# A hybrid scan and attention backbone: decay rows spread by DMA and masked on GpSimd; the second attention's value products on all 128 columns

### What is the reference?

```python
def _ssd_scan(x, dt, a, bm, cm, init_state):
...
    a_cum = jnp.cumsum(a_dt, axis=-1)
    tri = jnp.tril(jnp.ones((L, L), bool))
    decay = jnp.exp(jnp.where(tri, a_cum[..., :, None] - a_cum[..., None, :], -jnp.inf))
    cb = jnp.einsum('bclgn,bcsgn->bgcls', cc, bc)
    y_diag = jnp.einsum('bgjcls,bcsgjp->bclgjp', cb[:, :, None] * decay, xd)
...
def _attend(q, k, v):
    s = jnp.einsum('bqkgd,bskd->bkgqs', q, k).astype(jnp.float32) * (q.shape[-1] ** -0.5)
    p = jax.nn.softmax(s, axis=-1).astype(v.dtype)
    return jnp.einsum('bkgqs,bskd->bqkgd', p, v)
```

### What does the change do?

The row of one head and direction is no longer spread by TensorE. The conv stage stores both row tiles to DRAM; a DMA then reads one row into all 128 partitions of a decay buffer, of which there are eight, each used by one unit (head and direction) in turn and given free by the head's product. GpSimd adds the mask in place, ScalarE takes the exponential in place from SBUF. The selecting matrix, the split rows and the bf16 masks are gone. In the second attention each value product has a head's values doubled over all 128 columns and writes 128 rows of PSUM; heads go one after the other, and VectorE takes one head's output every second step, after the normalising.

```diff
@@ -166,11 +166,6 @@
         def _(dve):
             dve.memset(pad, 0.0).then_inc(zeroed, 1)
             dve.wait_ge(const_in, 16)
-            dve.tensor_copy(k.identb.bitcast(BF16), k.ident)
-            negb = k.negb.bitcast(BF16).rearrange("p (g t l) -> p g t l", g=2, t=NT)
-            for g, col in enumerate((C_NEGF, C_NEGB)):
-                for t in range(NT):
-                    dve.tensor_copy(negb[:, g, t, :], k.const[:, col:col + P])
 
 
 def modulation_stage(k, load_stream):
@@ -580,10 +575,12 @@
     v["conv"] = part(2 * CONV_W).rearrange("p (s n) -> p s n", s=2)
     v["btok"] = part(NT * 256).rearrange("p (t n) -> p t n", t=NT)
     sel_at = at
-    v["sel"] = part(16 * P)[0:SEL_ROWS, :]
+    spare_at = at
+    part(16 * P)
     cb_at = at
-    v["cb"] = part(2 * TOK).rearrange("p (g n) -> p g n", g=2)
-    v["decay"] = part(4 * TOK).rearrange("p (s d n) -> p s d n", s=2, d=2)
+    v["cb"] = k.rw[:, 0:2 * TOK].rearrange("p (g n) -> p g n", g=2)
+    part(2 * TOK)
+    later = part(4 * TOK)
     v["xd"] = part(4 * NT * HD).rearrange("p (s d t n) -> p s d t n", s=2, d=2, t=NT)
     sc = rest[:, cb_at:cb_at + 6 * D]
     v["diag"] = sc[:, 0:6 * 5 * P].rearrange("p (c w n) -> p c w n", c=6, w=5)
@@ -609,9 +606,10 @@
     v["rowf"] = small(TOK)[0:16, :]
     v["rowb"] = small(TOK)[0:16, :]
 
-    stacked = k.overlay("cum_parts", k.misc_at + at2, 2 * TOK, F32R)[0:SEL_ROWS, :]
-    v["row_parts"] = [stacked[:, d * TOK:(d + 1) * TOK] for d in range(2)]
-    v["sel_r"] = k.overlay("sel_r", rest_at + sel_at, 16 * P, F32R)[0:SEL_ROWS, :]
+    v["decay"] = [rest[:, spare_at + s * TOK:spare_at + (s + 1) * TOK] for s in range(2)]
+    v["decay"] += [m[:, at2 + s * TOK:at2 + (s + 1) * TOK] for s in range(2)]
+    v["decay"] += [later[:, s * TOK:(s + 1) * TOK] for s in range(4)]
+    v["cum_in"] = [k.nc.alloc_semaphore(f"cum_in{s}") for s in range(len(v["decay"]))]
     return v
 
 
@@ -626,6 +624,14 @@
     return Product(k, "xbc", groups, v["ring"], lambda which, eng, j, ps, link: copy_out(which, eng, dsts[j], ps))
 
 
+def load_cum(k, v, sp, u):
+
+
+    s = u % len(v["decay"])
+    row = u % 2 * HEADS + u // 2
+    sp.dma_start(v["decay"][s], k.cums[row:row + 1, :].to_broadcast([P, TOK])).then_inc(v["cum_in"][s], 16)
+
+
 def conv_stage(k, v):
 
 
@@ -634,7 +640,7 @@
 
     nc, io = k.nc, k.io
     par_in, par_T, par_ok = k.sem("conv_par_in"), k.sem("conv_par_T"), k.sem("conv_par_ready")
-    bc_in, sel_in = k.sem("ssd_bc_in"), k.sem("sel_in")
+    bc_in, cum_out = k.sem("ssd_bc_in"), k.sem("cum_rows_out")
     padded, conved, silued, chain = k.sem("pads_zeroed"), k.sem("conved"), k.sem("silued"), k.sem("conv_chain")
     diag_ok, pe_conved, pe_silued = k.sem("tap_diagonals"), k.sem("conved_on_pe"), k.sem("silued_from_pe")
     turned, copied = k.sem("xs_turned"), k.sem("xs_copied")
@@ -666,7 +672,12 @@
             sp.dma_start(dtb_b, io["ssm_dt_bias"].rearrange("a d h -> a (d h)").to_broadcast([P, 32]))\
                 .then_inc(bc_in, 16)
             sp.dma_start(v["bc"][:, 64:80], io["ssm_D"].to_broadcast([P, 16])).then_inc(bc_in, 16)
-            sp.dma_start(v["sel"], io["sel"]).then_inc(sel_in, 16)
+            sp.wait_ge(cum_rows, 1)
+            for d, row in enumerate((v["rowf"], v["rowb"])):
+                sp.dma_start(k.cums[d * HEADS:(d + 1) * HEADS, :], row).then_inc(cum_out, 16)
+            sp.wait_ge(cum_out, 32)
+            for u in range(4):
+                load_cum(k, v, sp, u)
 
         @block.gpsimd
         def _(pool):
@@ -724,14 +735,6 @@
                     dve.tensor_copy(v["rowf"][:, 512:TOK], k.ps[0:16, 5, 0:256])
                     dve.tensor_copy(v["rowb"][:, 0:512], k.ps[0:16, 6, :])
                     dve.tensor_copy(v["rowb"][:, 512:TOK], k.ps[0:16, 7, 0:256]).then_inc(cum_rows, 1)
-                    dve.wait_ge(cum_rows, 1)
-                    dve.wait_ge(sel_in, 16)
-                    for parts, row in zip(v["row_parts"], (v["rowf"], v["rowb"])):
-                        link(dve.tensor_scalar(parts, v["sel"][:, 0:TOK], 0.0, None, ALU.mult))
-                        link(dve.tensor_copy(parts[0:16, :], row))
-                        link(dve.tensor_tensor(parts[32:48, :], row, parts[0:16, :].bitcast(F32), ALU.subtract))
-
-                    dve.tensor_copy(v["sel_r"], v["sel"])
                 if c == 4:
 
                     dve.wait_ge(cum_T, 1)
@@ -830,20 +833,34 @@
 
 def ssd_diagonal_stage(k, v):
 
+
     nc = k.nc
     cb_done, cb_ok = k.sem("cb_prod"), k.sem("cb_copied")
-    bcast, decayed, scaled, xd_ok = k.sem("cum_bcast"), k.sem("decayed"), k.sem("decay_x_cb"), k.sem("xd_ready")
-    yprod, y_ok, chain = k.sem("ydiag_prod"), k.sem("ydiag_taken"), k.sem("ydiag_chain")
-    raw = v["raw"]
-    negb = k.negb.bitcast(BF16).rearrange("p (g n) -> p g n", g=2)
+    masked, decayed, scaled, xd_ok = k.sem("cum_masked"), k.sem("decayed"), k.sem("decay_x_cb"), k.sem("xd_ready")
+    yprod, y_ok = k.sem("ydiag_prod"), k.sem("ydiag_taken")
+    raw, decay = v["raw"], v["decay"]
     xs4 = v["xs"].rearrange("p t (h n) -> p t h n", n=HD)
     y4 = v["y"].rearrange("p t (h n) -> p t h n", n=HD)
-    NU = 2 * HEADS
-
-    def cum_ps(u):
-        return k.ps[:, 2 * (u % 2):2 * (u % 2) + 2, :].rearrange("p a n -> p (a n)")[:, 0:TOK]
+    NU, NB = 2 * HEADS, len(decay)
 
     with k.stage() as block:
+        k.stage_sems += v["cum_in"]
+
+        @block.sync
+        def _(sp):
+            for u in range(4, NU):
+                if u >= NB:
+                    sp.wait_ge(yprod, (u - NB) // 2 + 1)
+                load_cum(k, v, sp, u)
+
+        @block.gpsimd
+        def _(pool):
+            for u in range(NU):
+                h, d = divmod(u, 2)
+                pool.wait_ge(v["cum_in"][u % NB], 16 * (u // NB + 1))
+                tile = decay[u % NB].rearrange("p (t l) -> p t l", t=NT)
+                mask = k.const[:, (C_NEGF, C_NEGB)[d]:(C_NEGF, C_NEGB)[d] + P].unsqueeze(1).to_broadcast([P, NT, P])
+                pool.tensor_tensor(tile, tile, mask, ALU.add).then_inc(masked, 1)
 
         @block.tensor
         def _(pe):
@@ -853,24 +870,7 @@
                     mm = pe.matmul(k.ps[:, 2 * g + t // LT, (t % LT) * P:(t % LT + 1) * P], raw[:, 8 + g, c],
                                    raw[:, 10 + g, c], start=True, stop=True)
                 mm.then_inc(cb_done, 1)
-            pe.wait_ge(cb_ok, 2)
-
-            def broadcast(u):
-                h, d = divmod(u, 2)
-                if u >= 2:
-                    pe.wait_ge(decayed, u - 1)
-                for bank, (a, b) in enumerate(((0, 512), (512, TOK))):
-                    out = k.ps[:, 2 * (u % 2) + bank, 0:b - a]
-                    pe.matmul(out, v["sel_r"][:, h * P:(h + 1) * P], v["row_parts"][d][:, a:b], start=True, stop=False)
-                    mm = pe.matmul(out, k.identb.bitcast(BF16), negb[:, d, a:b], start=False, stop=True)
-                mm.then_inc(bcast, 1)
-
-            broadcast(0)
-            broadcast(1)
             for h in range(HEADS):
-                if h + 1 < HEADS:
-                    broadcast(2 * h + 2)
-                    broadcast(2 * h + 3)
                 pe.wait_ge(scaled, 2 * h + 2)
                 pe.wait_ge(xd_ok, 2 * h + 2)
                 if h >= 2:
@@ -878,7 +878,7 @@
                 for t in range(NT):
                     for d in range(2):
                         mm = pe.matmul(k.ps[:, 4 + h % 2, t * HD:(t + 1) * HD],
-                                       v["decay"][:, h % 2, d, t * P:(t + 1) * P], v["xd"][:, h % 2, d, t, :],
+                                       decay[(2 * h + d) % NB][:, t * P:(t + 1) * P], v["xd"][:, h % 2, d, t, :],
                                        start=(d == 0), stop=(d == 1))
                 mm.then_inc(yprod, 1)
 
@@ -886,20 +886,18 @@
         def _(act):
             for u in range(NU):
                 h, d = divmod(u, 2)
-                act.wait_ge(bcast, u + 1)
-                if h >= 2:
-                    act.wait_ge(yprod, h - 1)
+                act.wait_ge(masked, u + 1)
                 for t in range(NT):
-                    e = act.activation(v["decay"][:, h % 2, d, t * P:(t + 1) * P], cum_ps(u)[:, t * P:(t + 1) * P],
-                                       ACT.Exp, bias=v["nac"][:, t, 16 * d + h:16 * d + h + 1])
+                    part = decay[u % NB][:, t * P:(t + 1) * P]
+                    e = act.activation(part, part, ACT.Exp, bias=v["nac"][:, t, 16 * d + h:16 * d + h + 1])
                 e.then_inc(decayed, 1)
 
         @block.vector
         def _(dve):
             for g in range(2):
                 dve.wait_ge(cb_done, g + 1)
-                dve.tensor_copy(v["cb"][:, g, :], k.ps[:, 2 * g:2 * g + 2, :].rearrange("p a n -> p (a n)")[:, 0:TOK])\
-                    .then_inc(cb_ok, 1)
+                src = k.ps[:, 2 * g:2 * g + 2, :].rearrange("p a n -> p (a n)")[:, 0:TOK]
+                dve.tensor_copy(v["cb"][:, g, :], src).then_inc(cb_ok, 1)
```

(24 more changed lines are left out.)

### What does the profiler show before the change?

The page is one execution under the profiler, slowest core; times in us unless marked ns, Lnnn a source line. Parts: engine busy times, 40 slices in busy tenths (PEclk is TensorE's granted clock), DMA queues, the critical chain, the costliest instruction groups (busy, mean ns, idle before and its releaser), DMA issues. The chain is left out here.

```text
span 3276.4 us, 31857 instructions
## 1 busy us (share of the span) xinstructions
PE 2650.7 (81%) x12326; PEld 2002.7 (61%) x12334; DVE 1886.8 (58%) x2116; ACT 1542.7 (47%) x1729; POOL 673.1 (21%) x300
## 2 busy tenths in 40 slices
PE   6959899668997778539999998194887379999993
PEld 2349566356885446438888887172335368888882
DVE  6841643723223873438777775627663378777773
ACT  5631232121112652128777775323552067777772
POOL 0000000110001110025454553000000044545441
PEclk9979855889999889559999999595999589999996
DMA  8930000102323111429999995411001379999992
GB/s 300 363 104 9 6 1 1 52 19 71 103 59 71 17 11 58 165 83 383 373 368 371 371 373 205 150 51 39 1 1 41 130 276 371 364 370 366 364 359 97
DMA packets 170679, 566.53 MB, mean 173 GB/s; under 512 B 52739, under 2 KB 67691, under 8 KB 121323
## 3 DMA queue, kind: packets, MB, share of 16 engines
q1 hardware_dynamic: 151455, 543.43, 45.6%
q0 software_dynamic: 19072, 21.05, 1.9%
HBM read 567.01 MB, written 43.53 MB: 186 GB/s over the span
## 5 line engine op out<-in xcount | busy, mean ns | idle before, releaser
L1875 ACT ACTIVATE expert_parts<-expert_raw 128x2048 fp32r<-128x2048 f32 x384 | 732.6, 1921 | 234.2 <-PE ps L1714 149.5
L1774 DVE TENSOR_TENSOR expert_parts<-expert_raw,expert_parts 128x2048 fp32r<-128x2048 f32 x320 | 731.5, 2320 | 97.6 <-ACT expert_parts L1875 97.6
L1714 PE MATMUL ps<-expert_parts,expert_rows_T 128*128 128x512 f32 x3072 | 747.3, 399 | 4.7 <-DVE expert_rows_T L1932 4.7
L1714 PEld LDWEIGHTS ps<-expert_parts,expert_rows_T 128*128 128x128 f32 x3072 | 575.2, 189 | 140.7 <-DVE expert_rows_T L1932 5.5
L1714 PE MATMUL ps<-expert_parts,expert_hidden_T 128*128 128x512 f32 x1536 | 364.8, 393 | 7.5 <-issue 7.5
L1714 PEld LDWEIGHTS ps<-expert_parts,expert_hidden_T 128*128 128x128 f32 x1536 | 291.3, 190 | 70.6 <-issue 7.9
L1774 POOL TENSOR_TENSOR expert_parts<-expert_raw,expert_parts 128x2048 fp32r<-128x2048 f32 x64 | 302.4, 4725 | 22.3 <-ACT expert_parts L1875 20.6
L363 PE MATMUL ps<-const,work 128*128 128x128 f32 x224 | 53.1, 417 | 197.7 <-DVE work L345 101.6
L1736 POOL DMA_INDIRECT pairs<-expert_rows,misc x64 | 98.1, 1533 | 548.6 <-ACT expert_rows L1895 539.7
L1730 POOL DMA_INDIRECT expert_rows<-rows,misc x64 | 179.3, 2801 | 44.6 <-PE ps L1818 33.4
L363 PEld LDWEIGHTS ps<-const,work 128*128 128x128 f32 x224 | 42.8, 219 | 208.2 <-DVE work L345 106.4
(11 more groups left out here) (328 smaller groups left out, 4379.9 us busy)
## 6 DMA issues: line engine op xcount, KB each, us to landing
expert_raw<-in_moe_w_gate_dram SPq DMA_DIRECT2D x128, 1024.0 KB, 6.8
expert_raw<-in_moe_w_up_dram SPq DMA_DIRECT2D x128, 1024.0 KB, 7.5
expert_raw<-in_moe_w_down_dram SPq DMA_DIRECT2D x128, 1024.0 KB, 8.0
mod_raw<-in_w_mod_dram SPq DMA_DIRECT2D x48, 1024.0 KB, 5.7
naqkv_raw<-in_ab_w_in_dram SPq DMA_DIRECT2D x24, 512.0 KB, 3.6
work<-pairs SPq DMA_DIRECT2D x20, 512.0 KB, 8.9
work<-mods SPq DMA_DIRECT2D x16, 512.0 KB, 7.1
xbc_raw<-in_ab_w_in_dram SPq DMA_DIRECT2D x12, 512.0 KB, 4.7
```

What stands on the lines that cost most here:

```text
L1714: mm = pe.matmul(out, stat[a], move[b], start=(first and i == 0), stop=(last and i == 2))
L1774: return eng.tensor_tensor(r["low"][i % SPLIT], r["raw"][i % RAW], r["high"][i % SPLIT].bitcast(F32), ALU.subtract)
L1875: act.activation(r["high"][i % SPLIT], r["raw"][i % RAW], ACT.Copy).then_inc(hi_ok, 1)
```

### How long did it take before?

| what | before |
| --- | --- |
| time, median of three | 3274.51 us (3273.43 to 3278.32) |
| profiled execution: time, span | 3278.15 us, 3276.4 us |
| busy share of the span: PE, DVE, ACT, POOL | 81%, 58%, 47%, 21% |
| scan's diagonal stage: first and last start of the decay times C B^T product (L919, 958 ns each, x32) | 417.8, 552.7 us |
| its last instruction on VectorE (L907) | 561.14 us, 0.62 us long |
| stretch 418 to 556 us: PE, DVE, ACT, POOL busy; granted clock; DMA share | 134.72, 53.56, 51.10, 0.00 us; 0.50; 0.00 |
| one exponential of 128x128 (L893), twelve a head | 377 ns pipelined, 1.66 us for six |
| one scaling of the inputs (L916), two a head; one take (L907) | 551 ns; 614 ns |
| splitting and copying the rows on VectorE in the conv stage (L730 to L734) | 375.82 to 381.3 us |
| mask copies on VectorE at the start (L169, L173) | 4.68 to 6.5 us |
| broadcasts of 512 KB from the modulation rows, issue to landing | 4.5 us (two in the gate stage), 7.1 us (sixteen elsewhere) |
| second attention, 2292 to 2482 us: PE, DVE, ACT busy; granted clock | 152.83, 113.60, 95.86 us; 0.99 |
| its usual step, start of a pair of maxima to the next (2404.51 to 2410.72 us) | 6.2 us |
| its last value products (24 matmul records from 2472.31 us) | 5.1 us |

### What was expected?

The prediction took TensorE to bound the scan's diagonal stage, before and, narrowly, after the change. Gains of 60 us there, 1.5 at the start and 3.5 in the second attention made 65, so 3209 us, range 3192 to 3227.

### What happened to the run time?

Faster: a run takes 1.5% less time than it did.

The changed kernel takes 3225.77 us (median of four, 3223.67 to 3228.18) against 3275.82 us for the kernel before (median of four): a ratio of 0.9847, 95% interval 0.983 to 0.9864, so 50 us faster. The profiled spans differ by the same 50.0 us (3276.4 and 3226.4).

A forecast was written before the change was run, and what follows sets the result against it.

The forecast's parts named there:

- the forecast gain of 60 us: Scan's diagonal stage: sixteen heads end 83 us after a first product at about 418 us, near 501 instead of 561.8.
- TensorE is left with 5.17 us a head, and the clock stays at its low level: Diagonal stage: without broadcasts only head products stay on TensorE, 5.17 us a head, at a granted clock of 0.50.
- VectorE needs 3.6 us a head, GpSimd 3.6, so both keep up with TensorE: Diagonal stage: VectorE's and GpSimd's 3.6 us a head each stay below 5.17, so TensorE still sets the pace, narrowly.
- GpSimd shares ports badly with VectorE: Diagonal stage: port sharing, together with slow DMA broadcasts, takes a head over 9.4 us, about 3285 us; chance of slower 0.02.
- strongest way to slower: Diagonal stage: crawling DMA broadcasts and bad port sharing take a head over 9.4 us, about 3285 us; chance of slower 0.02.
- a DMA that crawls: Diagonal stage: DMA broadcasts take above 13 us a unit's pair, part of the slower case of about 3285 us.
- A mask addition takes 1.4 us, 1.8 contended: GpSimd in the diagonal stage: 768 columns estimated from a 128x1024 add of 1.89 us, giving 3.6 us a head.
- Eight buffers cover the round trip, narrowly: Diagonal stage: four heads (20.7 us) cover DMA 7, masks 3.6, exponential and scaling 3, and product 5.2, about 19.
- ScalarE needs 3.3 us a head: Diagonal stage: ScalarE's work of 3.3 us a head fits within TensorE's 5.17 us.
- Nothing from the conv stage, 1.5 us from the start: Dropping the row splitting (5.5 us of VectorE) saves about nothing, as TensorE ends that stage; mask copies save 1.5 us.
- The second attention gains 3.5 us: Second attention: taking heads singly removes the longer step seven times, 7 us; the tail grows by about 3.5 net.
- serial full-width products fit into TensorE's wait: Second attention: the serial pair, 0.85 us more, fits a gap of about 1 us awaiting ScalarE's copy of turned probabilities.

### Why was the prediction right in direction and too high in size?

The forecast was 3209 us, from a gain of 65 us; the kernel takes 3226 us, 50 us less than before. The measured time is 1 us inside the upper end of the stated range, and partly so because misses offset each other. The main cause of the gain: TensorE was the pace of the scan's diagonal stage (its broadcast and mask products stood beside the head products, 9.0 us a head at the 1.2 GHz level), and the change takes these products off it, which shortened the stage from 151.1 to 107.6 us. The changed scan with the old attention is 48 us faster than the kernel before. The main cause of the shortfall: GpSimd's mask additions block VectorE's operations, 1.6 us each time. Without them the stage takes 90.9 us, the forecast gain of 60 us, and the kernel 3209.2 us in its one run. That this last one is the forecast figure is chance, as the forecast had the second attention 3 us too low. By terms, forecast and measured: the diagonal stage 60 and 43.4 us, the start 1.5 and 2.0, the second attention 3.5 and 6.5; the stages between lost 2.4 and the rest gained 0.5.

- Forecast: TensorE is left with 5.17 us a head, and the clock stays at its low level. Right. In the changed kernel a head's product takes 5.15 us at a granted clock of 0.50, the same level as before, and without mask additions sixteen heads follow one another every 5.12 us.
- Forecast: VectorE needs 3.6 us a head, GpSimd 3.6, so both keep up with TensorE. This step failed, and it is the bulk of the error, 16.6 us of the stage's forecast gain of 60. The two engines' times were set side by side, each against TensorE's, as if VectorE ran freely beside GpSimd. The sum allowed 0.4 us of contention for a GpSimd addition and none for VectorE. The prediction did name "GpSimd shares ports badly with VectorE" as half of its strongest way to slower, above 9.4 us a head; what came is this mechanism at a smaller size. Its other half, a DMA that crawls, did not come: a row landed in 4.5 us. In the trace a VectorE operation with two inputs in SBUF that meets a mask addition takes 2.15 us in place of 0.55, or 2.56 in place of 0.95. Four blocked operations and a take of about 0.6 come to 2 x (2.15 + 2.56) + 0.6 = 10 us less overlaps, and with fourteen decay buffers in place of eight, where the first heads met all four, a head did take 9.13 us there; with eight buffers the mean from the first product to the last take is 96.0 / 16 = 6.0 us. When the additions were done on a scratch tile and nothing waited for them, the stage was still 109.2 us, against 107.6 in the changed kernel and 90.9 without any additions. The Trainium skill, "SBUF — State Buffer", section "SBUF: two separate sides", calls the port pair that VectorE and GpSimd share an exclusive lock which one of them holds for a whole instruction, against VectorE's operations with two SBUF inputs among others. The trace agrees: the same 1.6 us is added to a 0.55 us operation and to a 0.95 us one, which is a wait and not a lower rate. VectorE's takes, with one input in PSUM and one in SBUF, kept their 0.61 us wholly beside additions.
- Forecast: A mask addition takes 1.4 us, 1.8 contended. Mis-sized. It was scaled from a 128x1024 operation of 1.89 us, read as an add where the kernel has a multiplication by one number per head; measured, an addition of 768 columns takes 1.8 us by itself and 2.29 us beside VectorE's operations. The Trainium skill, "GPSIMD Engine Reference", section "Elementwise — side-by-side cycle accounting", gives 4497 ns for a float32 add of 2048 elements; an estimate from it for 768 is 1.7 us, near the 1.8 of the trace.
- Forecast: Eight buffers cover the round trip, narrowly. Not refuted, and the ring is not what lengthened the stage. Without mask additions, so with a shorter trip, eight buffers gave no pause at all, and with them six more buffers made the stage 8 us longer (115.7 us), since GpSimd then waited less for rows and blocked VectorE more. No run had the full trip without the blocking.
- Forecast: ScalarE needs 3.3 us a head. It needs 3.7, as six exponentials took 1.86 us in place in SBUF and 1.66 us from PSUM before. That is still under 5.17, so nothing hung on it.
- Forecast: Nothing from the conv stage, 1.5 us from the start. Right. The start gained 1.7 us, and the conv stage, with 5.5 us less for VectorE, is as long as it was within 0.3 us.
- Forecast: The second attention gains 3.5 us. It gained 6.5 us. That serial full-width products fit into TensorE's wait was right: they end 0.34 us before the next transposes can start. What ends that wait is VectorE's normalising of the probabilities, though, and not ScalarE's copy of the turned ones, which in the kernel before ended 0.15 us earlier. The new order with single takes took 6.0 us off the loop, where 7 were forecast: the loop had six long steps and not seven. The term that was missing: the full width itself shortens each step from 6.20 to 6.06 us, 3.6 us over the loop. With half columns in the new order the step was 6.20 us and the weight load idled 0.17 us before each first value product; at full width it does not. The tail grew by 3.1 us, where 3.5 were forecast.
- Not in the sum: between the two stages the changed kernel's profiled run lost 2.4 us, nearly all of it in the neighbourhood attention, whose granted clock was 0.80 to 0.86 by stretches where it had been 0.83 to 0.89. These stages were not changed. From the diagonal stage to the second attention it was 1700.3 us before and 1702.7 after, and in the two runs that put parts of the old second attention back into the changed kernel 1699.4 and 1704.8 us. So 2.4 us lies within the spread of executions.

### What carries over to other kernels?

Work moved to GpSimd is not free for VectorE merely because each of them fits beside the pacing engine. Where both work on SBUF tiles with two inputs, count each VectorE operation that may meet a GpSimd one as waiting for it (1.6 us here; operations with one input in PSUM did not wait), and look whether their added time still fits into a step. Short VectorE operations beside long GpSimd ones suffer most, and a deeper ring can make it worse by letting GpSimd run without pauses, as here. Ask of a mask whether it can be applied once to an operand that is reused; here that would need an exponential that can't overflow on what is not yet masked, and no run here shows such a kernel. And ask of a product made wider whether it lies in a wait, before its doubled time is counted as a loss.

### What did the hardware show beyond what was expected?

- The full block costs the same whatever is blocked: 0.55 to 2.15 us and 0.95 to 2.56 us, while takes with one input in PSUM stay at 0.61 us. GpSimd is slowed in turn, 1.80 to 2.29 us an addition.
- Product weights on half of TensorE's columns were loaded 0.17 us later behind transposes than full-width ones, which start at once; a pair on the two halves takes 1.08 us for two products, two products on one and the same half take 1.93 us, and two at full width 1.88.
- TensorE's clock came up at different times in executions of nearly the same program: in the first 12 to 13 us of the second attention it was 0.53 in one and 0.74 in another, which moved the stage by about 5 us.
- A row of 3 KB spread to 128 partitions by DMA (384 KB) landed 4.5 us after its issue in the median, at a mean of 103 GB/s over the stage, and never set the pace.
